# Long convolution in four groups of channels, own slots of the tail in another order, and unread products in the waits of TensorE

## The diff under test

The convolution runs in four groups of 256 channels. For group g the transposes of u come beside slot 5 + g (hyena 0 to 7 are slots 0 to 7, decay 0 to 7 are slots 8 to 15), the forward products beside 6 + g, the inverse products beside 7 + g, and a new step that sums the rows back to channels beside 8 + g. The product of two complex spectra is split: VectorE multiplies u by the real and by the imaginary part only, and the inverse has eight products of a 32-row output for each group, where it had 16 for all channels (32 now). `YBO` is written by four small multiplies in place of one behind two transposes. The slots gate_a 2 and 3 move behind decay 7 and branch_b 0 and 1 in front of it. `busy(n)` puts n products on TensorE that nobody reads, 128x128 by 256 columns, 14 in all. Some buffers move, and with them the conditions on which a slot may be loaded.

```diff
-OWN_LATER = slots("output_gate", 4) + slots("gate_a", 4)
-BESIDE_HYENA = [OWN_FIRST[a:b] for a, b in ((0, 2), (2, 4), (4, 5), (5, 7), (7, 9), (9, 10), (10, 11), (11, 12))]
-SECOND = (beside(slots("hyena", 8), BESIDE_HYENA) + beside(slots("decay", 8), [[slot] for slot in OWN_LATER])
-          + [slot for name in ("branch_b", "value", "branch_a", "out") for slot in slots(name, 4)] + slots("peer", 8))
+BESIDE_HYENA = [OWN_FIRST[a:b] for a, b in ((0, 2), (2, 4), (4, 6), (6, 8), (8, 9), (9, 11), (11, 12), (12, 12))]
+BESIDE_DECAYS = [[slot] for slot in slots("output_gate", 4) + slots("gate_a", 2) + slots("branch_b", 2)]
+SECOND = (beside(slots("hyena", 8), BESIDE_HYENA) + beside(slots("decay", 8), BESIDE_DECAYS)
+          + slots("branch_b", 4)[2:] + slots("gate_a", 3)[2:] + slots("value", 4) + slots("gate_a", 4)[3:]
+          + [slot for name in ("branch_a", "out") for slot in slots(name, 4)] + slots("peer", 8))
...
+def in_order(steps):
+    return [(name, slot - after) for slot in range(16) for name, after in steps if 0 <= slot - after < 4]
+SPECTRAL_PE = in_order((("channels", 8), ("inverse", 7), ("forward", 6)))
+SPECTRAL_ACT = in_order((("rows", 7), ("odd", 6)))
...
+            def forward(g):
+                pe.wait_ge(S["ut_copied"], g + 1)
...
+                for part in range(2):
+                    for odd in range(2):
+                        last = mm(ps[:, 5 + part, odd * 256:(odd + 1) * 256], DFT[:, part * 2 + odd, :],
+                                  UT[:, odd * 256:(odd + 1) * 256])
+            def inverse(g):
+                pe.wait_ge(S["y_spectrum"], g + 1)
...
+                for n in range(2):
+                    for j in range(4):
+                        part, end = (j // 2 + n) % 2 if j < 2 else n, j % 2
+                        rows = U if (j < 2) == (n == 1) else BY_REAL
+                        table = j if j < 2 or n == 0 else j + 2
+                        last = mm(ps[j * OWN:(j + 1) * OWN, 7, 0:256], IDFT[:, table, :], rows[:, part, end, :], n == 0, n == 1)
+            def channel_sums(g):
+                pe.wait_ge(S["u_spectrum_copied"], spectral("rows", g))
+                for c in range(2):
+                    last = mm(ps[:, 7, 256 + c * OWN:256 + (c + 1) * OWN], YP[:, tile(c)], rep[:, 0:OWN])
+            def spectral_steps(slot):
+                for step, after in ((channel_sums, 8), (inverse, 7), (forward, 6), (u_transposes, 5)):
+                    if 0 <= slot - after < 4:
+                        step(slot - after)
...
+            def busy(count):
+                for _ in range(count):
+                    mm(ps[:, 2, 0:256], ident[:, :], aux[:, 0:256])
...
+            branch_step(2)
+            branch_step(3)
+            pe.wait_ge(S["channels_taken"], 7)
+            busy(3)
             level(0)
             level(1)
             pe.wait_ge(S["channels_taken"], 8)
-            pe.wait_ge(S["operand_copied"], 3)
-            transposed(2, 0, YBT, "columns_transposed")
-            pe.wait_ge(S["yb_ready"], 1)
-            for n in range(4):
-                own_step("branch_b", n, 2, lambda k: YBO[:, k, :])
-                level(n + 2)
+            for n in range(2, 6):
+                busy(1)
+                level(n)
             far_scores()
+            own_step("gate_a", 2, 3, own)
             scores_transposed()
-            pe.wait_ge(S["rows_taken"], 4)
             pe.wait_ge(S["tables_loaded"], 80)
+            busy(1)
...
+            own_step("gate_a", 3, 3, own)
+            busy(2)
             pe.wait_ge(S["o_dve"], 2)
-            transposed(4, 0, OTS, "columns_transposed")
+            transposed(2, 0, OTS, "columns_transposed")
+            for n in range(4):
+                own_step("branch_a", n, 4, of(hgrn_t))
+            busy(2)
+            pe.wait_ge(S["merged_ready"], 1)
...
             for n in range(4):
                 own_step("out", n, 0, of(merged_t))
+            busy(2)
             pe.wait_ge(S["merged_ready"], 2)
...
+            def spectral_products(g):
...
+                V.tensor_tensor(U[:, :, 0, :], even, ODD, ALU.add)
+                step(V.tensor_tensor(U[:, :, 1, :], even, ODD, ALU.subtract))
+                V.tensor_tensor(BY_REAL, U, KR[:, :, columns].unsqueeze(1).broadcast_to([128, 2, 2, 256]), ALU.mult)
+                V.tensor_tensor(U, U, KI[:, :, columns].unsqueeze(1).broadcast_to([128, 2, 2, 256]), ALU.mult).then_inc(S["y_spectrum"], 1)
...
-            u_part(0, UR)
-            keyed(1)
-            V.tensor_tensor(YR, UR, flat(KR), ALU.mult)
-            step(V.tensor_tensor(UR, UR, flat(KI), ALU.mult))
-            u_part(1, UI)
-            low, high = slice(0, D), slice(D, 2 * D)
-            for y, kernel, parts, op in ((UR, KR, UR, ALU.subtract), (YR, KI, UI, ALU.add)):
-                step(V.tensor_tensor(YT, UI, flat(kernel), ALU.mult))
-                V.tensor_tensor(YT[:, low], y[:, low], YT[:, low], op)
-                step(V.tensor_tensor(y[:, high], y[:, high], YT[:, high], op))
-                V.tensor_tensor(parts[:, low], YT[:, low], y[:, high], ALU.add)
-                V.tensor_tensor(parts[:, high], YT[:, low], y[:, high], ALU.subtract).then_inc(S["y_spectrum"], 1)
```

More of the change, by code:

```diff
@@ L87 @@
-             ("value", 0): zone(6, 7), ("value", 1): zone(24, 25), ("value", 2): zone(16, 17), ("value", 3): zone(28, 29),
-             ("branch_a", 0): zone(23, 30), ("branch_a", 1): (14, 15), ("branch_a", 2): (0, 1), ("branch_a", 3): (2, 3),
+             ("output_gate", 0): zone(2, 3), ("output_gate", 1): (14, 15), ("output_gate", 2): zone(14, 15),
+             ("output_gate", 3): zone(26, 27), ("gate_a", 0): zone(10, 11), ("gate_a", 1): zone(16, 17),
+             ("branch_b", 0): zone(28, 29), ("branch_b", 1): zone(32, 33), ("branch_b", 2): zone(18, 19),
@@ L89 @@
+             ("branch_b", 3): zone(6, 7), ("gate_a", 2): zone(2, 3), ("value", 0): (14, 15), ("value", 1): zone(24, 25),
+             ("value", 2): zone(14, 15), ("value", 3): zone(16, 17), ("gate_a", 3): zone(28, 29),
+             ("branch_a", 0): zone(32, 33), ("branch_a", 1): zone(18, 19), ("branch_a", 2): (0, 1), ("branch_a", 3): (2, 3),
              ("out", 0): (4, 5), ("out", 1): (6, 7), ("out", 2): (10, 11), ("out", 3): (12, 13),
-             ("peer", 0): zone(0, 1), ("peer", 1): zone(2, 3), ("peer", 2): zone(6, 7), ("peer", 3): zone(24, 25),
@@ L99 @@
[L99 to L103, removed]
+DATA_GONE = ((("gate_b", 1), 0, "kernel_spectrum", 2), (("output_gate", 0), 0, "kernel_spectrum", 4),
+             (("branch_b", 3), 0, "u_ready", 4), (("value", 1), 0, "y_spectrum", 4), (("peer", 2), 0, "keys_ready", 8))
@@ new lines @@
+OWN_BEHIND = {("hyena", 2): slots("output_gate", 2), ("hyena", 4): [("output_gate", 2), ("gate_a", 0)],
+              ("hyena", 5): [("output_gate", 3), ("gate_a", 1)], ("hyena", 6): [("branch_b", 0)],
+              ("decay", 0): [("branch_b", 1)], ("decay", 1): [("branch_b", 2)], ("decay", 3): [("gate_a", 2), ("branch_b", 3)],
+              ("decay", 4): [("value", 0)], ("decay", 5): [("value", 2), ("value", 1)],
+              ("decay", 7): [("value", 3), ("gate_a", 3)] + [slot for name in ("branch_a", "out") for slot in slots(name, 4)]
+              + slots("peer", 8)}
@@ L163 @@
 TOGETHER = ([[p] for p in range(RING)] + [[6, 7], [10, 11], [12, 13], [14, 15]]
-            + [zone(*units) for units in ((16, 17), (2, 3), (28, 29), (14, 15), (6, 7), (26, 27, 24, 25), (23, 30), (32, 33),
-                                          (18, 19), (10, 11, 0, 1))])
+            + [zone(*units) for units in ((2, 3), (14, 15), (26, 27), (24, 25), (10, 11, 0, 1), (16, 17), (28, 29), (32, 33),
+                                          (18, 19), (6, 7))])
 NARRIVED = len(TOGETHER)
@@ L247, with spectral @@
  squares_spread row_queries_copied columns_transposed""".split()
+def in_order(steps):
+    return [(name, slot - after) for slot in range(16) for name, after in steps if 0 <= slot - after < 4]
+SPECTRAL_PE = in_order((("channels", 8), ("inverse", 7), ("forward", 6)))
+SPECTRAL_ACT = in_order((("rows", 7), ("odd", 6)))
+def spectral(name, group):
+    steps = SPECTRAL_PE if (name, group) in SPECTRAL_PE else SPECTRAL_ACT
+    return steps.index((name, group)) + 1
 def build(nc, dram):
@@ L616, in transposed, with u_transposes @@
                 last.then_inc(S[done], 1)
+            def u_transposes(g):
+                pe.wait_ge(S["u_ready"], g + 1)
+                if g:
+                    pe.wait_ge(S["ut_copied"], g)
+                for t in range(TOK):
+                    for c in range(2):
+                        last = nc.tensor.transpose(ps[:, 4, (2 * t + c) * 128:(2 * t + c + 1) * 128],
+                                                   UC[:, 2 * g + c, t:SEQ:2], ident[:, :])
+                last.then_inc(S["u_transposed"], 1)
+            def forward(g):
+                pe.wait_ge(S["ut_copied"], g + 1)
+                if g:
+                    pe.wait_ge(S["y_spectrum"], g)
```

(155 more changed lines are left out.)

96 lines of the change are left out of this document (33 added, 63 removed).

## The program it belongs to

```python
def bidirectional_fftconv(u, h_fwd, h_bwd, bias):
    L = u.shape[1]
    kern = jnp.concatenate([h_fwd, jnp.zeros_like(h_fwd[:1]), h_bwd[1:][::-1]], axis=0)
    uf = jnp.fft.rfft(u, n=2 * L, axis=1)
    kf = jnp.fft.rfft(kern, n=2 * L, axis=0)
    y = jnp.fft.irfft(uf * kf[None], n=2 * L, axis=1)[:, :L]
    return y + u * bias

def hybrid_mixer(xn, ...):
    proj = xn @ w_in                       # (256, 1024) @ (1024, 10240)
    q, zf_fwd, zf_bwd, inp, og, hy, gates = split(proj)
    ...                                    # forget gates from zf; keys, queries, values by head
    o = hgrn2_chunk_scan(forward) + hgrn2_chunk_scan(backward)
    o = rmsnorm(o, hgrn_norm_g)
    y_a = (o * silu(og)) @ w_branch_a
    x0, x1, v = split(centred_short_conv(hy, conv_w, conv_b))
    y_b = (x0 * bidirectional_fftconv(v * x1, h_f, h_b, hyena_bias)) @ w_branch_b
    g_a, g_b = split(gates)
    return (sigmoid(g_a) * y_a + sigmoid(g_b) * y_b) @ w_out
# behind it: peer_ffn (product keys, top 16 of 256 candidates, gathers of 32 expert rows per partition)
```

## The kernel as it stood

| | us |
|---|---|
| runs before | 682.48, 696.58, 697.15 (median 696.58) |
| profiled execution, its own time | 683.4 |
| span of its slowest core (core 2) | 681.6 |
| spans of the eight cores | 668.2 to 681.6 |
| TensorE busy (matmul) | 561.6 (82%) |
| VectorE busy | 360.6 (53%) |
| ScalarE busy | 303.0 (44%) |
| GpSimd busy | 399.6 (59%) |

### One profiled run, no edit

How to read it: one execution, slowest core, us unless ns; L and a number is a source line. 1 busy time by engine, 2 the same in 40 slices (tenths; PEclk the granted TensorE clock), 3 DMA queues, 4 the chain that set the end, 5 groups by cost and what they waited for, 6 DMA issues and landing times.

```text
span 681.6 us, 10332 instructions; the slowest of 8 cores (668.2 to 681.6 us)
## 1 busy us (share of the span) xinstructions
PE 561.6 (82%) x4084; PEld 435.6 (64%) x4084; DVE 360.6 (53%) x739; ACT 303.0 (44%) x501; POOL 399.6 (59%) x224
## 2 busy tenths in 40 slices
PE   3999999999999999999998999899977873132225
PEld 3778798876988788888875577788854541010101
DVE  3265465706456666566666224759972029934340
ACT  5471765847554655556566354656621212100001
POOL 3789562263978899889952564667600006775430
PEclk9899999999999999999997999999987997555557
DMA  8879631182899999997665599948969967999992
GB/s 242 245 217 308 192 124 63 63 250 90 245 292 294 282 276 276 274 288 235 187 196 161 139 344 306 301 139 256 306 195 328 297 255 212 323 336 329 320 368 92
DMA packets 44355, 164.37 MB, mean 241 GB/s; under 512 B 5188, under 2 KB 5588, under 8 KB 43284
## 3 DMA queue, kind: packets, MB, share of 16 engines
q1 hardware_dynamic: 32532, 116.75, 56.0%
q0 software_dynamic: 11344, 44.36, 19.4%
q10 hardware_dynamic: 432, 2.62, 1.1%
HBM read 162.53 MB, written 1.18 MB: 240 GB/s over the span
## 4 chain that ended last, share of the span: by engine, by line
PE 62%; DMA 18%; DVE 10%; ACT 4%; issue 3%; POOL 2%; DVEq 0%; SPq 0%; POOLq 0%
PE ps L1246 60%; DMA ring<-in_stream 6%; DMA big<-in_peer_u,big 3%; DMA big<-in_peer_v,big 3%; DMA high_ring<-in_peer_v,big 3%; DMA big<-in_filt 1%; POOL big L562 1%; DVE ps L2294 1%; PE ps L1546 1%; DMA x<-in_x 1%; POOL ring_lo L1311 1%; DVE big L1225 1%; ACT ring_hi L1772 1%; DVE big L1006 0%; DVE big L2039 0%
## 5 line engine op out<-in xcount | busy, mean ns | idle before, releaser
L1311 POOL TENSOR_TENSOR ring_lo<-ring,ring_hi 128x1024 fp32r<-128x1024 f32 x128 | 312.6, 2464 | 134.1 <-ACT ring_hi L1772 133.7
L1246 PE MATMUL ps<-h_both,ring_hi 128*128 128x512 f32 (+1 forms) x800 | 221.2, 348 | 2.7 <-DVE ffn_lo L2302 1.4
L1772 ACT CAST ring_hi<-ring 128x1024 fp32r<-128x1024 f32 x128 | 132.7, 1050 | 106.9 <-DMA ring<-in_stream 85.2
L1246 PE MATMUL ps<-h_both,ring_lo 128*128 128x256 f32 x608 | 171.5, 282 | 0.0
L1246 PE MATMUL ps<-big 128*32 128x256 f32 (+13 forms) x1052 | 96.1, 393 | 89.9 <-DMA big<-in_peer_v,big 51.6
L1246 PEld LDWEIGHTS ps<-h_both,ring_hi 128*128 128x128 f32 x800 | 138.8, 191 | 30.0 <-issue 8.6
L1246 PEld LDWEIGHTS ps<-big 128*32 128x32 f32 (+6 forms) x1052 | 55.9, 150 | 126.1 <-DMA big<-in_peer_v,big 47.4
L1246 PEld LDWEIGHTS ps<-h_both,ring_lo 128*128 128x128 f32 x608 | 116.1, 191 | 0.3
L1246 PE MATMUL ps<-ring_hi,h_both 128*128 128x512 f32 (+1 forms) x320 | 83.6, 346 | 0.5 <-POOL ring_lo L1311 0.5
L1246 PEld LDWEIGHTS ps<-ring_hi,h_both 128*128 128x128 f32 x320 | 56.7, 193 | 10.1 <-issue 2.2
L1225 DVE CUSTOM_DVE_ANT_0 big<-big,ps 128x1024 f32<-128x1024 f32 x32 | 37.5, 1217 | 41.5 <-DMA big<-in_peer_u,big 41.5
(11 more groups left out here) (300 smaller groups left out, 644.7 us busy)
## 6 DMA issues: line engine op xcount, KB each, us to landing
ring<-in_stream SPq DMA_DIRECT2D x142, 512.0 KB, 6.5
big<-in_stream SPq DMA_DIRECT2D x66, 512.0 KB, 8.0
high_ring<-in_stream SPq DMA_DIRECT2D x10, 512.0 KB, 10.3
big<-in_cmp_values POOLq DMA_DIRECT2D x2, 1024.0 KB, 9.1
x<-in_x SPq DMA_DIRECT2D x2, 512.0 KB, 4.8
big<-in_fdecay POOLq DMA_DIRECT2D x1, 1024.0 KB, 6.5
big<-in_w POOLq DMA_DIRECT2D x1, 1024.0 KB, 5.6
wrow<-in_post POOLq DMA_DIRECT2D x2, 512.0 KB, 8.4
```

The source lines that it names most:

```text
L1246: return nc.tensor.matmul(out, lhsT, rhs, start=start, stop=stop, skip_group_check=True)
L1311: P.tensor_tensor(rest_place(h), raw_place(h), rounded_place(h).bitcast(fp32), ALU.subtract).then_inc(S["split_lo"], 1)
L1772: A.copy(rounded_place(h), raw_place(h)).then_inc(S["split_hi"], 1)
```

## Timing with the edit

Slower: a run takes 4.3% more time than it did.

The changed kernel is slower: 714.4 us (median of 4 runs, 711.8 to 763.7) where the kernel before took 691.3 us (median of 4, 682.5 to 697.2). The ratio is 1.043, with a 95% interval of 1.034 to 1.051. The forecast was 678 us.

The account below looks back on a forecast made before the run. The path was taken to run over TensorE almost alone until the last decay slot, then alternate between TensorE, ScalarE and VectorE. -1.2 - 2.6 + 0.2 - 3 + 1 = -5.6 us from 683.4: 678 us, range 667 to 691.

Parts of the forecast that it names:

- the transfers keep up: Second block, behind the last decay slot: matmul instructions wait for the other engines and not for weights; no size given.
- The convolution in the middle, put at +0.2 us: Middle of the kernel: idle 1.7 us goes, the inverse takes 16 products more at 0.12 us each; about 0.2 us worse.
- one old wait of 1.7 us: Idle time from 436 to 440 us in the middle, which the change was to remove.
- The clock: Uncertain term: filled waits recover half of what low clock costs (about 2 + 2 + 2 us), -3 us.
- The added products: Inverse transform in the middle: 16 products more, at 3.71 / 32 = 0.12 us each.
- -1.2: Before the first branch slot: two transposes and one multiply by x0 leave the path, 506.34 to 507.55, -1.2 us.
- -2.6: Stage behind the convolution: four own slots leave the levels, which keep alternating with VectorE; -2.6 of 3.7 us.
- -3: Clock gain from unread products and moved slots filling waits, half of about 2 + 2 + 2 us; levels stay thin.
- +1: The 14 unread products delay what follows them by about 1 us in all.
- late weights, for 687 us: DMA at 0.96 in 504 to 508: weights land late, unread products delay real work; slower by over 2% had 0.06.
- the gathers behind the selection: End of the kernel: nothing of them changes, so what the middle gains should pass to the end.

## Review

### Why the prediction was wrong

The forecast was 678 us, about 1% faster, and the kernel came out 4.3% slower. The main cause is a dependence that the change put into the middle of the kernel: the inverse products of groups 1 to 3 wait for a multiply of 0.23 us on VectorE, which stands behind the work on the keys of the same decay slot in VectorE's order. That work waits for ScalarE's sigmoids, and these for the product that TensorE has just finished. TensorE therefore stops three times for 5.7 us, 17.0 us in all, on every core. With the two calls on VectorE exchanged and nothing else, the three waits are 1.2 us together, and the kernel takes 702.5 us where the kernel before takes 701.5 on the same chip; on another chip, 691.7 us against 690.1, where the changed kernel takes 711.1 and 713.8.

- The forecast said that the transfers keep up and that the waits are for other engines: right. TensorE had no wait for weights in the stretch of the loss. The DMA share was low there (0.27 from 440 to 460 us on core 5) because TensorE was late to free the buffers.
- The convolution in the middle, put at +0.2 us: this is the step that failed. I looked at one old wait of 1.7 us that would go (six of the eight cores did not even have it), added 16 products, and said that VectorE's work is not on the path. I never wrote down the order of each engine's instructions around the new semaphores. The change put VectorE's work on the path: the stage from the first hyena slot to the keys of decay slot 7 took 124.4 us before and 156.2 after. On one core, on a chip where all three kernels were traced, the loss of 30.5 us up to the end of the decay products is 19.8 us of TensorE's idle time, 6.5 us of low clock and 4.1 us of added work.
- The clock: I treated it as something that the change could only mend. The pauses lower it: the inverse of group 1, with the forward products behind it, took 5.28 us behind such a pause and 3.00 us where products that nobody reads filled the pause; filled in this way, the stage is 6 us shorter (150.1 us where it was 156.2) although the multiply comes as late as before. The Trainium skill (TensorE: Matmul & The Clock Gate, section "HAM oscillation") describes this pattern for waits on transfers in a loop, which throttle the clock anew in each turn. The granted clock here agrees, with waits on another engine: on core 5 it is 1.00 at 440 to 444 us, 0.50 at 448 to 452 us behind the first wait, and 0.78 and 0.71 in the stretches of 20 us that hold the other two.
- The added products: the inverse was priced right (+1.9 us, about 2 measured), but I left out the new sums back to channels (2.1 us) and the forward products and transposes cut in pieces (0.9 us), so TensorE is busy 4.1 us longer. Against this stand no saved 1.7 us: even with the two calls exchanged, 4.4 us of waits remain where this core had none before, and 2.8 us of them are one product of spectra that took 3.38 us, beside a subtraction of GpSimd, where the others took 1.22.
- The tail, put at -5.8 us with all terms (-1.2, -2.6, -3 and +1): it gained 1.3 us. The -1.2 us of the transposes and the multiply before the branch slots came in part: on one core, from the keys of decay slot 7 to the first branch slot or level, 5.13 us before and 4.65 with the two calls exchanged. The -2.6 us of own slots taken out from among the levels did not: most of their work had run while VectorE made the operands of the next level (0.77 us each), and from there to the value slots the stretch grew from 12.9 us to 14.2. In the same pair of traces the clock gave back about 1.7 us in the value slots and 1.7 from branch_a to the selection (12.5 and 3.7 us for runs of products that had taken 14.2 and 5.4; without the unread products they are as fast, so it was not these that did it), and the step between value and branch_a, into which a table load of ScalarE (1.28 us) had moved, grew by 0.4 us.
- The 14 unread products, put at +1 us and a share of -3: the stage behind the decay slots took 52.5 us with them and 52.5 us without. They raise the clock from 0.66 to 0.83 in 20 us of the levels, where a level's products are 0.2 us shorter for it, and they cost 1.0 us where two of them stand behind branch_a.
- The way to the other side that I named was late weights, for 687 us. The time did end on the other side, by another mechanism.
- What no term had: the changed kernel reaches the first hyena slot 4.6 us earlier (4.4 to 6.0 on another chip). One VectorE instruction there took 3.1 us before, because it ran beside a subtraction of GpSimd, and 0.75 after, because a transfer issue of 0.55 us had moved in front of that subtraction. Behind TensorE's longer wait for it the clock stood at 0.51 for some 5 us before, and at 1.00 after. This gain is luck, and it makes the loss look smaller; what else is in it is open.

What stays open: the forecast let the gathers behind the selection pass the gain on unchanged, but the last stage, from the selection to the end, is 2 to 3 us longer on both chips where the kernel before was traced (120.8 us before and 123.7 with the change; 120.9 before, 124.0 and 122.9 with it). No run isolates this, and single cores differ by up to 9 us in this stage.

### What to carry to other kernels

When a change splits a step into a pipeline over several engines, write down for every new wait what stands ahead of the signal in the signalling engine's own order, and follow it to its last releaser: a short operation that frees a buffer, queued behind long work that it does not need, costs a round trip, and moving it ahead cost nothing here. Work in the shadow of another engine's alternation is not saved by taking it away; price it, and the clock too, by how much shorter the stretch gets.

### What the runs showed of the hardware

An elementwise product of two operands on VectorE (128x1024) took 1.23 us, and 3.38 us when it began while GpSimd ran a subtraction, which was slower then as well. VectorE and GpSimd of the changed kernel with the multiply by x0 moved ahead of the keys, core 4 (L1060 and L1061 are the last two products of the spectra of a group; start us, us, engine, line, operation; idle time before in brackets):

```profile
431.98 1.23 DVE L1060 TENSOR_TENSOR big<-big 128x1024 f32<-128x1024 f32 x1
433.12 3.38 DVE L1061 TENSOR_TENSOR big<-big 128x1024 f32<-128x1024 f32 x1
```

```profile
426.35 2.38 POOL L1360 TENSOR_TENSOR ring_lo<-ring,ring_hi 128x1024 fp32r<-128x1024 f32 x1 [0.88 <-ACT ring_hi L1821]
432.15 6.57 POOL L1360 TENSOR_TENSOR ring_lo<-ring,ring_hi 128x1024 fp32r<-128x1024 f32 x2 [3.41 <-ACT ring_hi L1821]
```

Two of GpSimd's took 6.57 us (3.27 and 3.33), where one took 2.38. The slow product is the one for which TensorE waits 2.8 us. The Trainium skill (GPSIMD Engine Reference, section "Specifications") says that GpSimd's interfaces to SBUF are shared with VectorE, with contention for instructions that have two SBUF inputs; this pair of rows agrees, since L1061 reads both operands from SBUF. L1060, also with two such inputs, had begun 0.17 us ahead of GpSimd and kept its 1.23 us. One core shows what the order of the two starts is worth: in another trace of the same kernel, on core 0, GpSimd began 0.16 us behind L1061 and not ahead of it; L1061 took 1.22 us, the wait of 2.8 us is absent, and from the first hyena slot to the keys of decay slot 7 this core has the shortest time of the eight, 130.7 us where the others have 132.5 to 135.1. The start does not decide for every instruction: in the two traces of the kernel before, a `tensor_scalar` of 128x1024 with one tensor operand, in the norm ahead of the second block, began 0.1 to 0.5 us ahead of a subtraction of GpSimd on 14 of the 16 cores, and took 3.03 to 3.38 us there. On the other two cores GpSimd began behind its end, and it took 0.75.
